# A hybrid attention, S5 and mixture-of-experts layer: another order and other PSUM places for the u blocks, x first, small inputs as host rows

**Profile.** One profiled execution on the slowest core, in us unless ns is written; L12 is line 12 of the kernel. 1 busy time (PEld: TensorE's weight loads), 2 busy tenths in 40 slices (PEclk: granted clock), 3 DMA queues, 4 the chain that ended last, 5 costly groups with the idle time before them and its releaser, 6 DMA issues.

```text
span 1590.3 us, 21527 instructions
## 1 busy us (share of the span) xinstructions
PE 1482.4 (93%) x8146; PEld 633.9 (40%) x8147; DVE 512.6 (32%) x1447; ACT 284.5 (18%) x666; POOL 130.7 (8%) x208
## 2 busy tenths in 40 slices
PE   4999999999999899899999999999999999999985
PEld 2457544455444445333333333333333333333322
DVE  8648344322334346821121211212111121211216
ACT  3221241143122322121111100101001010100111
POOL 4001000321300230000000000000000000000011
PEclk9999999999999899899999999999999999999998
DMA  9995888972487689899999979999979999999975
GB/s 321 374 387 188 309 323 318 313 195 88 167 296 290 249 325 401 359 398 430 428 428 427 396 307 430 428 428 428 428 283 405 428 428 428 429 428 427 428 304 220
DMA packets 94038, 559.24 MB, mean 352 GB/s; under 512 B 12781, under 2 KB 17677, under 8 KB 61945
## 3 DMA queue, kind: packets, MB, share of 16 engines
q1 hardware_dynamic: 75744, 510.19, 79.6%
q0 software_dynamic: 17760, 45.64, 8.4%
q10 hardware_dynamic: 482, 2.70, 0.5%
HBM read 565.78 MB, written 41.84 MB: 382 GB/s over the span
## 4 chain that ended last, share of the span: by engine, by line
PE 82%; DMA 11%; DVE 3%; ACT 3%; issue 1%; SPq 0%; POOL 0%; DVEq 0%; ACTq 0%; POOLq 0%
PE bank L860 25%; PE bank L879 12%; DMA ring<-in_exp_w_gate_up 6%; PE bank L2513 6%; PE bank L792 6%; PE bank L2397 5%; PE bank L2247 4%; PE bank L350 3%; DMA ring<-in_ada_w 3%; PE bank L2440 2%; PE bank L799 2%; DMA ring<-in_w_in 2%; PE bank L869 1%; DVE BC L618 1%; PE bank L2225 1%
## 5 line engine op out<-in xcount | busy, mean ns | idle before, releaser
L860 PE MATMUL bank<-ring,BC 128*64 128x512 f32 x1984 | 452.4, 598 | 10.7 <-issue 6.4
L860 PEld LDWEIGHTS bank<-ring,BC 128*64 128x64 f32 x1984 | 142.7, 138 | 302.0 <-issue 287.6
L879 PE MATMUL bank<-ring,BC 128*64 128x512 f32 x992 | 219.7, 595 | 16.7 <-ACT BC L740 16.1
L597 DVE COPY MOD<-bank 128x512 f32<-128x512 f32 x31 | 21.4, 692 | 409.7 <-PE bank L799 409.7
L879 PEld LDWEIGHTS bank<-ring,BC 128*64 128x64 f32 x992 | 70.6, 137 | 142.8 <-issue 140.3
L792 PE MATMUL bank<-H,MOD 128*64 128x512 f32 x496 | 117.3, 592 | 0.3 <-DVE H L2107 0.3
L553 POOL DMA_INDIRECT y_dram<-BC,y_row x30 | 29.0, 965 | 910.9 <-DVE y_row L627 826.3
L2513 PE MATMUL bank<-ring,MT 128*128 128x512 f32 x224 | 101.4, 601 | 0.3 <-ACT BC L1460 0.3
L728 ACT COPY MOD<-bank 128x512 f32<-128x512 f32 x31 | 18.2, 586 | 441.1 <-PE bank L799 441.1
L2397 PE MATMUL bank<-ring,MT 128*128 128x512 f32 x192 | 85.4, 598 | 1.0 <-ACT X L1309 1.0
L624 DVE COPY BC<-bank 128x512 f32<-128x512 f32 x30 | 20.7, 692 | 160.9 <-PE bank L879 160.9
(11 more groups left out here) (575 smaller groups left out, 1447.2 us busy)
## 6 DMA issues: line engine op xcount, KB each, us to landing
ring<-in_exp_w_gate_up SPq DMA_DIRECT2D x128, 2048.0 KB
ring<-in_exp_w_down SPq DMA_DIRECT2D x64, 2048.0 KB
ring<-in_ada_w SPq DMA_DIRECT2D x96, 1024.0 KB, 7.9
ring<-in_w_in SPq DMA_DIRECT2D x20, 1024.0 KB, 10.4
y_dram<-con POOLq DMA_DIRECT2D x20, 1024.0 KB, 34.2
ring<-in_w_out SPq DMA_DIRECT2D x16, 1024.0 KB, 8.1
ring<-in_ssm_glu_w SPq DMA_DIRECT2D x4, 1024.0 KB, 19.4
X<-in_x_prompt ACTq DMA_DIRECT2D x1, 2048.0 KB, 14.4
```

The costliest lines, as they stand in the source:

```text
L860: mm = pe.matmul(bank[64 * i:64 * i + 64, 2, :], xT[:, q // 2, k % 4, 64 * (q % 2):64 * (q % 2) + 64], ring[:, at, 512 * (k % 4):512 * (k ...
L879: mm = pe.matmul(bank[64 * (c % 2):64 * (c % 2) + 64, 4 + c // 2, :], aT[:, j, :], ring[:, at, 512 * c:512 * c + 512], start=(j == 0), sto ...
```

**Old kernel.**

| | before |
|---|---|
| time, median of 3 runs | 1591.58 us (1589.45 to 1592.28) |
| the profiled execution's own time | 1592.16 us |
| its span | 1590.3 us |
| TensorE matmul busy | 1482.4 us, 93% |
| VectorE busy | 512.6 us, 32% |
| DMA, mean over the span | 352 GB/s |
| first matmul of the S5 loop (line 2329) | 165.41 us |

**Reference program.**

```python
mod = jnp.dot(jax.nn.silu(c), p['ada_w']) + p['ada_b']
sh1, sc1, g1, sh2, sc2, g2 = [m[:, None, :] for m in jnp.split(mod, 6, -1)]
h = _layernorm(x) * (1.0 + sc1) + sh1
proj = jnp.dot(h, p['w_in'])
q, k, v, u = jnp.split(proj, [D_ATTN, D_ATTN + D_KV, D_ATTN + 2 * D_KV], -1)
...
y_ssm, hr, hi = _s5(u, ...)          # needs all of u; A, B, C are made from lambda, log_step, b, c
...
x = _layernorm(DEEPNORM_ALPHA * x + g1 * o) * p['ln1_g'] + p['ln1_b']
...
f = _hier_moe(h2, ...)               # 32 experts, top 2 of 8 within the best of 4 groups
```

**Change tried.** The eight u blocks accumulate at the same time. Blocks 0 to 5 have banks 0 to 5; blocks 6 and 7 lie in the ends (columns 288 to 431) of banks 0, 1 and 2, 3, each as two halves of 144 tokens, with a matmul for each half. `u_part(1, j)` follows the second ada vector of quarter j + 1, and only `u_part(0, 3)` and `u_part(1, 3)` come after all ada chunks; the plan of the chunks has the same order. Both ada sums and their turned form share bank 6, B and the state bank 7. x is loaded ahead of the weights, by the queue of SyncE. Chunks other than the late ada ones are laid out by the host so that each partition reads one row of 8 KB; C, the state, lambda, and four vectors are host rows too, and the 16 loads of C and a memset become one load and two operations of GpSimd. Four memsets (128x2048) go from VectorE to GpSimd. VectorE has the LayerNorm of x, `h_quarter` and the tables in another order. The diff, cut to its core:

```diff
 
     plan = [("adaq", 0, x) for x in range(8)]
     for j in range(1, 4):
-        plan += [("adaq", j, x) for x in range(4)] + [("qkv", 3, j - 1)] + [("adaq", j, x) for x in range(4, 8)]
-    plan += [("qkv", 3, 3)] + [("qkv", 4, j) for j in range(4)]
+        for v in range(2):
+            plan += [("adaq", j, x) for x in range(4 * v, 4 * v + 4)] + [("qkv", 3 + v, j - 1)]
+    plan += [("qkv", 3, 3), ("qkv", 4, 3)]
     plan += [("ada", v, k) for v, k in ADA_SSM[0]]
     for j in range(12):
...
+    rows = []
+    for kind, v, k in chunk_plan():
+        if kind == "adaq":
+            x, i = k // 4, k % 4
+            rows.append(ada[:, 4 * i:4 * i + 4, x * D + 512 * v:x * D + 512 * v + 512])
+        elif kind == "qkv":
+            rows.append(win[k][:, :, 512 * v:512 * v + 512])
+        elif kind == "glu":
+            rows.append(glu[:, :, 256 * v:256 * v + 256])
+        elif kind == "out":
+            rows.append(wout[k][:, :, 512 * v:512 * v + 512])
+    return np.stack([r.reshape(P, 2048) for r in rows])
...
-                    dst, src = dst.rearrange("p (m n) -> p m n", m=4), wout[k][:, :, 512 * v:512 * v + 512]
-                sp.dma_start(dst, src).then_inc(landed[slot], 16)
+                    src = a["front_chunks"][front_place(plan, n)]
+                sp.dma_start(ring[:, slot, :], src).then_inc(landed[slot], 16)
...
+                for b, n in BLK:
+                    sp.dma_start(X[0:n, b, :], a["x_prompt"][0, P * b:P * b + P, :] if b < 2 else
+                                 a["x_sample"].rearrange("b t d -> (b t) d")).then_inc(S(f"x{b}_in"), 16)
+                load_chunks(sp, 0, PRE_RING)
+                sp.dma_start(MODf[:, 0:1026], a["ssm_c_rows"]).then_inc(S("c_in"), 16)
+                sp.dma_start(Braw.rearrange("p c q n -> p (c q n)"), a["ssm_b_rows"]).then_inc(S("b_in"), 16)
+                sp.dma_start(srow.rearrange("p j c n -> p (j c n)"), a["ssm_state_rows"]).then_inc(S("state_in"), 16)
+                load_chunks(sp, PRE_RING, n_glu + 5)
...
+            def u_places(m):
+
+                if m < 6:
+                    return [(m, 0, 0, T)]
+                return [(2 * m - 12 + i, T, T // 2 * i, T // 2 * (i + 1)) for i in range(2)]
+
+            def u_out(eng, copy, m, done):
+
+                if m % 4 == 3:
+                    eng.wait_ge(used, first[("qkv", 3 + m // 4, 3)] + 1)
+                else:
+                    eng.wait_ge(S("u_ps"), since("u_ps") + 3 * (m // 4) + m % 4 + 1)
+                for b, at, t0, t1 in u_places(m):
+                    for lo, hi, j in ((t0, min(t1, SEQ), NSC), (max(t0, SEQ), t1, -NPC)):
+                        if lo < hi:
+                            copy(UT[:, m, :, j + lo // QC:j + hi // QC],
+                                 bank[:, b, at + lo - t0:at + hi - t0].rearrange("p (j r) -> p r j", r=QC))\
+                                .then_inc(S(done), 1)
...
-                for i in range(3):
-                    dve_chain.tick(V.memset(ring[:, PRE_RING + i, :], 0.0))
-                V.memset(ring[:, PRE_RING + 3, :], 0.0).then_inc(S("ab_clear"), 1)
...
+                in_stats(*BLK[0])
...
+                in_stats(*BLK[1])
+                in_norm(*BLK[0])
+                in_norm(*BLK[1])
+                in_stats(*BLK[2])
+                in_norm(*BLK[2])
...
+                dve_chain.tick(V.tensor_copy(co[:, CR:CI + 1, :], pw[:, :, 3, :]))
+                dve.wait_ge(S("xt_ready"), 12)
+                h_quarter(0)
...
                 h_quarter(1)
-                h_quarter(2)
...
-                h_quarter(3)
+                h_quarter(2)
...
                 for i, k in enumerate((3, 0, 1, 2)):
+                    if i == 3:
+                        h_quarter(3)
                     ca_part(i, k)
...
-                for half in range(2):
-                    dve.wait_ge(used, first[("qkv", 3 + half, 3)] + 1)
-                    for m in (4 * half + 2, 4 * half + 3):
-                        u_out(V.tensor_copy, m, "u_ready")
+                for m in (2, 3, 6, 7):
...
                 def ada_quarter(j, v, i):
 
                     w = arrived(pe, first[("adaq", j, 4 * v + i)]).rearrange("p (k n) -> p k n", k=4)
-                    if j and i == 0:
-                        pe.wait_ge(S("mod01_in"), 2 * j - 1 + v)
+                    if i == 0 and v:
+                        pe.wait_ge(S("mod01_in"), 2 * j + 1)
+                    elif i == 0 and j:
+                        pe.wait_ge(S("modt_out"), j)
                     for g in range(4):
-                        mm = pe.matmul(bank[32 * g:32 * g + 32, 4 + v, :], cT[:, 4 * i + g, :], w[:, g, :],
+                        mm = pe.matmul(bank[32 * g:32 * g + 32, 6, :], cT[:, 4 * i + g, :], w[:, g, :],
                                        start=(i == 0), stop=(i == 3))
                     mm.then_inc(used, 1)
 
                 def mod_turned(j):
 
                     pe.wait_ge(S("mod01_in"), 2 * j + 2)
-                    if j:
-                        pe.wait_ge(S("modt_out"), j)
                     for v in range(2):
                         for k in range(4):
                             x = NROW * (4 * v + k)
-                            mm = pe.matmul(bank[:, 7, x:x + NROW], mod01[:, v, P * k:P * k + P], sum9[:, 0:NROW],
+                            mm = pe.matmul(bank[:, 6, x:x + NROW], mod01[:, v, P * k:P * k + P], sum9[:, 0:NROW],
                                            start=True, stop=True)
                     mm.then_inc(S("modt_ps"), 1)
 
-                def u_part(half, j):
+                def u_part(half, j, between=None):
 
                     pe.wait_ge(S("ht_ready"), 5 * j + 5)
                     w = arrived(pe, first[("qkv", 3 + half, j)]).rearrange("p (k n) -> p k n", k=4)
-                    for m in range(4):
+                    for m in range(4 * half, 4 * half + 4):
+                        if j == 3 and m == 6:
+                            pe.wait_ge(S("u_act"), since("u_act") + 4)
+                        elif j == 3 and m == 7:
+                            pe.wait_ge(S("u_ready"), 4)
                         for k in range(4):
-                            mm = pe.matmul(bank[:, 4 * half + m, 0:T], w[:, k, P * m:P * m + P], MT[:, 4 * j + k, :],
-                                           start=(j == 0 and k == 0), stop=(j == 3 and k == 3))
-                    mm.then_inc(used, 1)
+                            for b, at, t0, t1 in u_places(m):
+                                mm = pe.matmul(bank[:, b, at:at + t1 - t0], w[:, k, P * (m % 4):P * (m % 4) + P],
+                                               MT[:, 4 * j + k, t0:t1],
+                                               start=(j == 0 and k == 0 and m < 6), stop=(j == 3 and k == 3),
+                                               skip_group_check=True)
+                        if m % 4 == 3:
+                            mm.then_inc(used, 1)
+                        elif j == 3:
+                            mm.then_inc(S("u_ps"), 1)
+                        if between:
+                            between(m % 4)
 
...
                 for i in range(4):
                     ada_quarter(1, 0, i)
                 pe.wait_ge(S("bct_ready"), 4)
                 u_part(0, 0)
                 for i in range(4):
                     ada_quarter(1, 1, i)
-                for j in (1, 2):
-                    for x in range(8):
-                        ada_quarter(j + 1, x // 4, x % 4)
-                        b_turned(8 * j - 8 + x)
-                        if x == 1:
-                            mod_turned(j)
-                        if x == 3:
-                            u_part(0, j)
-                mod_turned(3)
+                u_part(1, 0, lambda x: mod_turned(1) if x == 0 else None)
+                for v in range(2):
+                    for i in range(4):
+                        ada_quarter(2, v, i)
+                        b_turned(8 * v + i)
+                    u_part(v, 1, lambda x: (mod_turned(2) if v and x == 0 else None, b_turned(8 * v + 4 + x)))
+                for i in range(4):
+                    ada_quarter(3, 0, i)
+                u_part(0, 2)
+                for i in range(4):
+                    ada_quarter(3, 1, i)
+                u_part(1, 2, lambda x: mod_turned(3) if x == 0 else None)
+                pe.wait_ge(S("bct_ready"), 20)
                 u_part(0, 3)
-                pe.wait_ge(S("bct_ready"), 20)
-                for j in range(4):
-                    u_part(1, j)
-                pe.wait_ge(S("u_ready"), 8)
+                u_part(1, 3)
+                pe.wait_ge(S("u_ready"), 10)
```

More of the change, by code:

```diff
@@ L145, in chunk_plan, with front_place, front_chunks @@
     return plan + [("ada", v, k) for v, k in ADA_LAST]
+def front_place(plan, n):
+    return sum(kind != "ada" for kind, _, _ in plan[:n])
+def front_chunks(ada_w, w_in, glu_w, w_out):
+    ada = ada_w[0].reshape(P, KD, 6 * D)
+    win = w_in[0].reshape(4, P, 4, QKV + DSSM)
```

(62 more changed lines are left out.)

159 lines of the change are left out of this document (76 added, 83 removed).

**Outcome.** Faster: a run takes 0.9% less time than it did.

| | before | after |
|---|---|---|
| median time, 5 runs each | 1591.58 us (1589.45 to 1597.08) | 1577.13 us (1575.74 to 1579.68) |
| ratio, 95% interval | | 0.991 (0.9899 to 0.9921) |
| profiled execution, its time / its span | 1592.16 / 1590.3 us | 1575.74 / 1573.7 us |
| first u part | 55.24 us | 49.43 us |
| first matmul of the S5 loop | 165.41 us | 149.90 us |

The kernel became 14.45 us faster by the medians, 0.9%. So the outcome lies in the first 150 us.

The account below looks back on a forecast made before the run. Chunks brought by DMA, then TensorE, were taken to bound the front stage: start 49 us plus 102.5 (64 + 20 + 9.5 + 6 + 3) put S5 near 152.5, 13 us sooner. 1591.6 - 13 = 1578.5 us, range 1572 to 1586.

Parts of the forecast that it names:

- The start of the first u part: In the front stage, the first u part was to start at about 49 us instead of 55.2.
- VectorE's shorter way to the first h quarter: Before the first u part, one of three reasons given together for its start moving from 55.2 to about 49 us.
- Then TensorE should bound the stage.: From the first u part to the end of u, TensorE work was to set the length, 102.5 us.
- The price of the halves: Blocks 6 and 7, 128 instructions of 144 tokens at 147 ns, 22 ns dearer each, were to add 3 us.
- The length of the other pieces: After the first u part's start: u parts 64 us, ada chunks 20, turns of B 9.5, turned ada vectors 6.
- VectorE and the shared bank: Rival in each quarter: VectorE's reordered chain or shared bank 6 stalls TensorE 2 to 3 us; slower at all, 0.05.
- The strongest way to the other side: Front stage: those stalls, halves costing double and a later start together give 1597 us; slower at all, 0.05.
- The way to the end: From the S5 loop on, the 13 us gained was to reach the end, giving 1578.5 us.

**Why the prediction held, and which of its steps missed.**

The prediction was 1578.5 us, between 1572 and 1586, and 1577.13 us was measured. Its mechanism held: the front stage got shorter in two ways, an earlier first u part and less idle time of TensorE behind it, and the gain reached the end.

**The main cause.** The front stage, up to the first matmul of the S5 loop, became 15.5 us shorter (165.41 to 149.90 us), and two things made it: the first u part began 5.8 us earlier, and the stretch from there to the S5 loop took 100.5 us instead of 110.2, in which TensorE's waits for chunks fell from 5.65 to 2.6 us and its wait of 2.27 us for VectorE was gone. With each part put back alone, the first matmul of the S5 loop came later by 6.95 us for the order of the u parts, 4.6 us for the 2 KB rows of the weights, 4.0 us for C in 16 pieces with B and the state on GpSimd's queue, and 2.4 us for x beside the weights, 0.4 of them at the first u part and 1.6 a drop of the clock. Of the 4.6 us for the rows, 2.2 are a drop of the clock too.

Order, rows and small loads add up to 15.5 us, but that this is the whole to the tenth is luck: it counts a drop of the clock and leaves x out, and order and rows put back together cost 10.9 us, not 11.5. The order, which the simultaneous accumulation of all eight blocks allows, is the largest part, about half of the whole: 6.95 us, and by an estimate 1.8 us more, as the old order had a u part first that waited 2.27 us for its h quarter, where the order put back had one that waited 0.46. The others are transfers. The host rows of lambda and the vectors, the memsets on GpSimd and VectorE's new order were not tried by themselves; with the order and the 2 KB rows of before but all else of the change, that matmul still came 5.05 us ahead of the kernel before, 3.4 at the first u part, and a wait for the h quarter that was 1.8 shorter, so that behind the first u part no gain is left over for the parts not tried.

**The start of the first u part.** I expected 49 us instead of 55.2, through larger rows, no C pieces and VectorE's shorter way to the first h quarter. Measured 49.43. The first two reasons were right, 3.0 and 4.3 us when put back alone; that is more than the 5.8 us that all of it brought, so they are not independent. The third had no part in it as far as x is concerned: with x some 2 us later, the first u part moved by 0.4 us. It is released by its weights in every kernel. The new order of VectorE was not tried.

**"Then TensorE should bound the stage."** Nearly. From the first u part to the S5 loop I summed 102.5 us and a microsecond for the last copies, 103.5, with nothing for waits; 100.5 were measured. But TensorE still waited for chunks at 121 and 124 us, 2.6 us in all, though the chunks come faster on average than they are used. One reason is the ring of six: with transposes of B between the matmuls, five chunks last TensorE 16 to 18 us where DMA brings them in 12.5 (one every 2.5 us), the ring is full and DMA idles (175 GB/s from 100 to 108 us); then TensorE takes four ada chunks in 3.6 us and after one u part the next ones are not there. A second reason, which was not tried by itself, lies in the same place. The second use of a chunk of the last four u blocks now comes at 105.8 us, and it releases five small loads of the attention sinks on GpSimd's queue. What DMA did from 109 to 112 us in the kernel after (packets, MB, share of 16 engines):

```profile
q0 software_dynamic: 42, 0.01, 52.5%
q1 hardware_dynamic: 79, 0.52, 44.9%
```

0.01 MB on GpSimd's queue took half of the engines' time, and from 110 to 114 us DMA moved 259 GB/s. With the order put back those loads came later, and it moved 426 in the same stretch. An estimate from 259 and 419 GB/s is 1.5 us of transfer lost, which is over half of the 2.6 us waited. A stage in which TensorE is the bound on average had a stretch in which it was not.

**The price of the halves.** This was the clearest mis-sized term. I priced an instruction of 144 tokens with new weights at 147 ns, as a transpose of 128 columns, and added 3 us. The chain shows 16 such instructions in 1.96 us, 122 ns each, against 1.94 us for 8 of 288 tokens: 0. The transposes between u blocks bear it out, 0.44 us for four (110 ns each) where between ada chunks it is 0.59. The 147 ns were the price of four transposes behind ada matmuls, not the floor of an instruction with new weights. The Trainium skill, "TensorE: Matmul & The Clock Gate", section "LDWEIGHTS (loading the stationary operand)", gives P / 1.2 ns for a load of P columns; an estimate from that page is 107 ns for 128 columns, under the 121 ns that half of 242 leaves for an instruction of 144 tokens. The spacing in the trace fits that, 110 ns for transposes and 122 for halves; one load's own record lasts about 190 ns there, and neighbouring records overlap (16 of them span 2.02 us).

**The length of the other pieces.** Turned ada vectors took 1.69 us in the chain where I had 1.97, half of the transposes 0.44 instead of 0.59, and four ada chunks in a row 3.6 us where I had 3.96; with the u parts a little under 8.0 us, almost 4 us less than booked. Against it stood 1.7 us more for the first u part, 9.69 instead of 8.00 us: in the profiled execution the granted clock was 0.50, the lower of the two levels (1.2 of 2.4 GHz), from 51 to 53 us, after a stretch in which TensorE had waited 1.4 and 1.5 us for chunks with 1 us of work between. In another execution of the same code it stayed at 1.00 and the part took 8.00 us. Taken together, 3 us for the halves and almost 4 for the other pieces off, 2.6 us of waits and 1.7 for the clock on, and the last copies in 0.7 us instead of 1, the sum comes to 100.7 us. It was 3 us too long in all, and would have been 7 without the waits and the clock, for which it had nothing; that is why the S5 loop came at 149.9 us and not at 152.5.

**VectorE and the shared bank.** The strongest way to the other side was that VectorE's new order or the single bank for ada sums and their turned form would stall TensorE. In the kernel after, no row of TensorE between the first u part and the last copies shows a wait for VectorE; it finished the last C table at 136.9 us, 12 us ahead of TensorE (10 expected). The opposite came out: with the order put back, TensorE waited 4.45 us for VectorE's B tables in one place, where the new order has a u part to do. That wait is not part of what the change removed: the kernel before has none there, and with the 2 KB rows put back too it was 0.53 us and the order still cost 6.3.

**The way to the end.** 15.5 us at the S5 loop, 14.45 in the medians. What follows took 1424.9 us before and 1423.8 after, and 1428.4 in the profile of the same kernel's second measurement, so that the difference between 15.5 and 14.45 is within what that part varies by.

**What to carry to other kernels.**

When a stage alternates between waiting for data and working off a backlog, price each part of a change at the one place where the stage hands over (here the first matmul of the next loop): causes of 4 to 7 us, hard to tell apart in a time that varies by 4 us, stand out there, where the same code repeats within half a microsecond. Look at the granted clock before adding them up: it put 2.2 us into one of them and 1.6 into another. Work that needs only a place in PSUM is worth most as filler between waits, and bank ends are a place: two matmuls of 144 tokens cost what one of 288 does here. A ring that is right on average can run dry after a stretch in which chunks are used fast; look at what is used per microsecond over one ring's length, not over the stage. And look at what else a moved step releases: small loads that ran where no data was waited for can come to stand just ahead of a wait.

**What the hardware showed that was not expected.**

- Rows of 8 KB moved 419 GB/s and rows of 2 KB 387 GB/s in the same stretch (15 to 27 us) by the same queue with the DMA engines busy all the time: 724 packets for 5.03 MB against 2332 for 4.65 MB. From 100 to 108 us, with the order of before in both, it was 420 and 386 GB/s. The Trainium skill, "DMA: Bandwidth & Descriptors", section "Why small descriptors are slow (HBM only)", states a fixed overhead of about 3 cycles for each packet at 32 bytes a cycle. An estimate from that page is 3 of 67 cycles for 2 KB and 3 of 259 for 8 KB, a difference of some 3%; the runs show 8% (419 / 387), so the direction agrees and the size does not.
- 16 pieces of C with B and the state, 1.3 MB on GpSimd's queue, held all DMA to 298 GB/s for 12 us beside weights in 8 KB rows, and to 264 GB/s beside weights in 2 KB rows, in the kernel before, where x came by a third queue at the same time. The packets of GpSimd's queue took 12.8% of the engines' time in the first and 36.5% in the second.
- TensorE's granted clock fell to the lower level at places where it had waited for chunks with about 1 us of work between the waits, but not in every execution: the first u part took 8.00, 8.00, 8.00, 8.00, 9.69, 10.15 and 10.78 us in the seven profiles of the new kernel and its variants, always behind a wait of 0.3 to 1.7 us. With the order put back, waits of 1.18 and 1.51 us around 1.07 us of work left the clock at 1.00; in the kernel after, waits of 1.39 and 1.51 us around 1.06 us did not. The Trainium skill, "TensorE: Matmul & The Clock Gate", section "HAM oscillation — how this bites in real kernels", describes a kernel whose clock drops after each wait of about 3 to 5 us for data. These profiles agree that the drop follows waits for data; here no single wait was longer than 1.7 us, and up to 2.8 us of the stage's length in one profile are due to it.
